# Dot products of the second modulation moved into the third chunk's attention, residual loads ordered behind w_out

**Profile.** The page is one execution under the profiler, slowest core; times in us unless marked ns, Lnnn a source line. Parts: engine busy times, 40 slices in busy tenths (PEclk is TensorE's granted clock), DMA queues, the critical chain, the costliest instruction groups (busy, mean ns, idle before and its releaser), DMA issues.

```text
span 1106.3 us, 15017 instructions; the slowest of 8 cores (1099.3 to 1106.3 us)
## 1 busy us (share of the span) xinstructions
PE 998.2 (90%) x6062; PEld 464.7 (42%) x6062; DVE 570.1 (52%) x996; ACT 449.4 (41%) x615; POOL 269.2 (24%) x272
## 2 busy tenths in 40 slices
PE   1276768899999999999969899999999999999998
PEld 0143334444444444444424344444444444444443
DVE  4358888854655666688317973223422225322244
ACT  2446776857888877765113351110011110011100
POOL 3025354455434445310213431000000000000000
PEclk9988889899999999999989999999999999999999
DMA  9994110164454646966993507222042220022034
GB/s 235 283 219 115 27 22 1 22 92 60 59 85 59 81 66 90 192 175 182 257 252 70 145 8 106 38 38 38 1 68 39 38 39 18 1 39 39 1 134 171
DMA packets 38598, 99.71 MB, mean 90 GB/s; under 512 B 2944, under 2 KB 7936, under 8 KB 36224
## 3 DMA queue, kind: packets, MB, share of 16 engines
q0 software_dynamic: 25760, 45.32, 28.1%
q1 hardware_dynamic: 12768, 53.42, 14.8%
HBM read 135.66 MB, written 8.39 MB: 130 GB/s over the span
## 4 chain that ended last, share of the span: by engine, by line
PE 72%; DMA 11%; DVE 10%; ACT 3%; issue 1%; POOL 1%; SPq 0%; DVEq 0%; POOLq 0%; ACTq 0%
PE psall L1128 25%; PE psall L1142 14%; PE psall L863 12%; PE psall L570 6%; DMA wo<-w_out 4%; PE psall L699 3%; PE psall L669 3%; DMA m1f<-mod 3%; PE psall L1067 2%; DVE h2T L1096 2%; PE psall L756 2%; DMA xsth<-xT 2%; PE psall L610 1%; DMA stg<-mod 1%; DVE stg L912 1%
## 5 line engine op out<-in xcount | busy, mean ns | idle before, releaser
L1128 PE MATMUL psall<-h2T,wu 128*128 128x512 bf16 x1408 | 305.0, 379 | 2.0 <-DVE actT L1132 1.4
L1128 PEld LDWEIGHTS psall<-h2T,wu 128*128 128x128 bf16 x1408 | 137.6, 98 | 168.5 <-DVE actT L1132 1.9
L1131 ACT ACTIVATE sil<-psall 128x512 f32<-128x512 f32 x88 | 52.5, 597 | 349.8 <-PE psall L1128 342.1
L1132 DVE TENSOR_TENSOR actT<-psall,sil 128x512 bf16<-128x512 f32 x88 | 60.7, 691 | 230.1 <-PE psall L1128 227.5
L672 ACT ACTIVATE pT<-psall 128x1024 bf16<-128x1024 f32 x160 | 160.2, 1024 | 30.2 <-PE psall L669 20.6
L1142 PE MATMUL psall<-actT,wd 128*128 128x512 bf16 x704 | 152.4, 379 | 0.0
L1145 DVE SCALAR_TENSOR_TENSOR xacc<-psall,dotc,xacc 128x512 f32<-128x512 f32 x96 | 72.1, 751 | 80.0 <-PE psall L1142 80.0
L1142 PEld LDWEIGHTS psall<-actT,wd 128*128 128x128 bf16 x704 | 68.9, 98 | 83.0
L359 POOL DMA_DIRECT2D wu<-w_up_p x22 | 15.8, 720 | 275.6 <-PE psall L1128 275.6
L863 PE MATMUL psall<-hT,rg 128*128 128x512 bf16 x320 | 75.8, 380 | 1.0 <-ACT csc L885 0.9
L570 PE MATMUL psall<-hT,wq 128*128 128x512 bf16 x256 | 60.9, 382 | 0.6 <-DVE ta L580 0.5
(11 more groups left out here) (169 smaller groups left out, 1348.8 us busy)
## 6 DMA issues: line engine op xcount, KB each, us to landing
stg<-mod SPq DMA_DIRECT2D x32, 512.0 KB, 4.4
rg<-w_c POOLq DMA_DIRECT2D x60, 256.0 KB, 4.6
wu<-w_up_p POOLq DMA_DIRECT2D x22, 512.0 KB, 5.4
m1f<-mod SPq DMA_DIRECT2D x8, 1024.0 KB, 29.9
xacc<-xT SPq DMA_DIRECT2D x4, 2048.0 KB, 16.8
out<-xacc SPq DMA_DIRECT2D x32, 256.0 KB, 2.2
cw<-w_c POOLq DMA_DIRECT2D x6, 768.0 KB, 16.8
xsta<-xT SPq DMA_DIRECT2D x2, 2048.0 KB, 16.0
```

The costliest lines, as they stand in the source:

```text
L1128: T.op("pe", lambda e, k=k, ab=ab: e.matmul(ps[bs + ab], lhsT=wu[us][:, ab, k, :], rhs=h2T[:, k, cc * 512:(cc + 1) * 512], start=(k == 0), ...
L1132: T.op("dve", lambda e: e.tensor_tensor(out=actT[:, fi, cc * 512:(cc + 1) * 512], in0=ps[bs + 1], in1=sil[si][:], op=ALU.mult), reads=[PS( ...
```

**Starting point.**

| what | before |
|---|---|
| time, median of 3 runs (lowest to highest) | 1108.11 us (1107.03 to 1109.01) |
| profiled execution: its own time | 1107.89 us |
| profiled execution: span of the slowest core | 1106.3 us |
| PE busy | 998.2 us (90%) |
| DVE busy | 570.1 us (52%) |
| ACT busy | 449.4 us (41%) |
| POOL busy | 269.2 us (24%) |
| dot products on DVE (L912) | 32, 41.7 us, mean 1308 ns |
| residual loads (xacc<-xT) | 4 of 2048 KB, median 16.8 us from issue to landing |
| chain that ended last: DMA wo<-w_out | 4% of the span |

**Task.**

```python
sh1, sc1, g1, sh2, sc2, g2 = split(silu(c) @ mod_w + mod_b, 6)   # (B, D) each
h = modulate(rms_norm(x, norm1_g), sh1, sc1)
proj = h @ w_in                                # q | k | v | pooling channels | gate logits
attn = window_attention(q, k, v, kc, vc, sink) # +-128 tokens and 256 context keys
mix = (ga * (attn @ w_attn_proj) + gp * (pool @ w_pool_proj)) @ w_out
x = x + g1 * mix
h = modulate(rms_norm(x, norm2_g), sh2, sc2)
a, b = split(h @ w_up, 2)
x = x + g2 * ((silu(a) * b) @ w_down)
```

**Patch.** The ring of weight loads has six slots in place of eight; the freed 4 KB become a first buffer for blocks of mod_w. With it silu(c) is computed at unit 16 in place of 24, two dot products are recorded in each of the units 16 to 23, three in every two units of 24 to 31 (three more buffers are added there, four in all), and the last four beside the merge of chunk 3. Before, eight were recorded in units 24 to 31 and 24 beside the merge of chunk 3. The four residual loads are made to wait until w_out has landed. In the second norm the product with the root is now always on VectorE, and the scale and shift after it may go to ScalarE or VectorE; before, the product could go to GpSimd or VectorE, and the scale and shift was on VectorE.

```diff
@@ -829,8 +829,8 @@
         r = rnext[0]
         rnext[0] += 1
         cc, j, p = rseq[r]
-        t = T.tile(kb(157.75 + 2 * ((r + 4) % 8)), [128, 8, 128], BF16, "rg%d" % r)
-        dma("pool", t[:].rearrange("p k n -> p (k n)"), c1wd[j, p], ("rg%d" % r,), "rg%d" % (r % 8))
+        t = T.tile(kb(157.75 + 2 * ((r + 4) % 6)), [128, 8, 128], BF16, "rg%d" % r)
+        dma("pool", t[:].rearrange("p k n -> p (k n)"), c1wd[j, p], ("rg%d" % r,), "rg%d" % (r % 6))
         ring[(cc, j, p)] = (t, "rg%d" % r)
 
     cwr = [None] * 8
@@ -904,11 +904,13 @@
 
         return [g_p, w_p, g_a, w_a]
 
-    dots = []
+    dots_n = [0]
 
     def dot(i):
-        sg, sgk = stg[i % 2], ("stg%d" % (i % 2),)
-        dma("sp", sg[:], mod2d[i], sgk, "stg%d" % (i % 2))
+        u = dots_n[0] % len(stg)
+        dots_n[0] += 1
+        sg, sgk = stg[u], ("stg%d" % u,)
+        dma("sp", sg[:], mod2d[i], sgk, "stg%d" % u)
         T.op("dve", lambda e: e.scalar_tensor_tensor(out=sg[:], in0=sg[:], scalar=0.5, in1=crep[:], op0=ALU.mult, op1=ALU.mult,
                                                      accum_out=dotc[:, i // 8, i % 8:i % 8 + 1]),
              reads=[sgk, ("crep",)], writes=[sgk, ("dotc", i)], cost=1.35)
@@ -960,7 +962,7 @@
         load_wpl()
 
     def rings():
-        for _ in range(8):
+        for _ in range(6):
             ring_load()
 
     fill = {}
@@ -988,13 +990,15 @@
         if ui == 24:
             for j in range(2, 8):
                 c1_load(j)
-            stg = [T.tile(kb(197.75 + 4 * i), [128, D], F32, "stg%d" % i) for i in range(2)]
+            stg += [T.tile(kb(193.75 + 4 * i), [128, D], F32, "stg%d" % (i + 1)) for i in range(3)]
+        if ui == 16:
+            stg = [T.tile(kb(169.75), [128, D], F32, "stg0")]
             crep = T.tile(kb(189.75), [128, D], F32, "crep")
             dma("sp", crep[:], crepd, ("crep",), "crep")
-            T.op("act", lambda e: e.activation(out=stg[1][:], in_=crep[:], func=AF.Tanh, scale=0.5), reads=[("crep",)], writes=[("stg1",)],
+            T.op("act", lambda e: e.activation(out=stg[0][:], in_=crep[:], func=AF.Tanh, scale=0.5), reads=[("crep",)], writes=[("stg0",)],
                  cost=1.06, tab="th")
-            T.op("dve", lambda e: e.scalar_tensor_tensor(out=crep[:], in0=stg[1][:], scalar=1.0, in1=crep[:], op0=ALU.add, op1=ALU.mult),
-                 reads=[("crep",), ("stg1",)], writes=[("crep",)], cost=1.3)
+            T.op("dve", lambda e: e.scalar_tensor_tensor(out=crep[:], in0=stg[0][:], scalar=1.0, in1=crep[:], op0=ALU.add, op1=ALU.mult),
+                 reads=[("crep",), ("stg0",)], writes=[("crep",)], cost=1.3)
         st, s = b_scores(*units[ui]) if ui < 32 else (None, [noop] * 5)
         p0, p1, ptail = b_pv(prev, ui) if prev is not None else (noop, noop, noop)
         n = len(fill[ui])
@@ -1007,8 +1011,12 @@
             for g in seg:
                 g()
         T.bias = 0
+        if 16 <= ui < 24:
+            dot(2 * ui - 32)
+            dot(2 * ui - 31)
         if 24 <= ui < 32:
-            dot(ui - 24)
+            for d in range(16 + 3 * (ui - 24) // 2, 16 + 3 * (ui - 23) // 2):
+                dot(d)
         prev = st
 
 
@@ -1017,7 +1025,8 @@
     xacc = [T.tile(kb(91.25 + 16 * i), [128, 8, 512], F32, "xacc%d" % i) for i in range(4)]
 
     def load_xacc(cc):
-        dma("sp", xacc[cc][:], xTd[:, 4096 * cc:4096 * (cc + 1)].rearrange("p (k n) -> p k n", k=8), ("xacc%d" % cc, "x"), "xacc%d" % cc)
+        dma("sp", xacc[cc][:], xTd[:, 4096 * cc:4096 * (cc + 1)].rearrange("p (k n) -> p k n", k=8), ("xacc%d" % cc, "x"), "xacc%d" % cc,
+            after=[("wo",)])
 
     rot = [0]
 
@@ -1035,8 +1044,8 @@
         if i == 5:
             load_xacc(2)
             load_xacc(3)
-        for d in range(4 + 4 * i, 8 + 4 * i) if i < 7 else ():
-            dot(d)
+        if i < 5:
+            dot(27 + i)
     dot_fin(1)
     dot_fin(2)
     dot_fin(3)
@@ -1092,10 +1101,14 @@
         ti = tctr[0] % 3
         tctr[0] += 1
         tk = ("tmp%d" % ti,)
-        tt_any(tmp[ti][:], xacc[cc][:, k, :], r[:], ALU.mult, [("xacc%d" % cc, k), rk], [tk], 1.3, 0.68)
-        T.op("dve", lambda e: e.tensor_scalar(out=h2T[:, k, cc * 512:(cc + 1) * 512], in0=tmp[ti][:], scalar1=dotc[:, 2, k:k + 1],
-                                              scalar2=dotc[:, 1, k:k + 1], op0=ALU.mult, op1=ALU.add),
-             reads=[tk, ("dotc", 16 + k), ("dotc", 8 + k)], writes=[("h2T", cc, k)])
+        T.op("dve", lambda e: e.tensor_tensor(out=tmp[ti][:], in0=xacc[cc][:, k, :], in1=r[:], op=ALU.mult),
+             reads=[("xacc%d" % cc, k), rk], writes=[tk])
+        dst = h2T[:, k, cc * 512:(cc + 1) * 512]
+        T.op(None, None, reads=[tk, ("dotc", 16 + k), ("dotc", 8 + k)], writes=[("h2T", cc, k)], alts={
+            "act": (lambda e: e.activation(out=dst, in_=tmp[ti][:], func=AF.Identity, scale=dotc[:, 2, k:k + 1],
+                                           bias=dotc[:, 1, k:k + 1]), 0.81),
+            "dve": (lambda e: e.tensor_scalar(out=dst, in0=tmp[ti][:], scalar1=dotc[:, 2, k:k + 1], scalar2=dotc[:, 1, k:k + 1],
+                                              op0=ALU.mult, op1=ALU.add), 0.65)})
 
     late = []
     for cc in range(4):
```

**Estimate beforehand.** The prediction took TensorE to bound the kernel where the change acts, but for two places. Its terms, 12 + 4.5 - 2.5, gave about 14 us off, 1094 us, 8 times in 10 between 1088 and 1102.

**Outcome.** Change in run time: +0.2%.

The change made no gain: after, the changed kernel, took 1110.78 us against 1107.72 us for before (medians of 15 runs each), a ratio of 1.002 with an interval of 1.0011 to 1.003. The profiled execution of after took 1107.49 us, one of its shortest, so its trace shows the two kernels about level and not the last 3 us.

A forecast was written before the change was run, and what follows sets the result against it.

The forecast's parts named there:

- Holding the residual loads: After chunk 3's merge: w_out lands at 542 to 550, before the merge ends; wait and slow restart, some 12 us, go.
- The w_out stage: Late dots and second norm crowd VectorE there; with most dots earlier and scale and shift shared, 4 to 5 us gained.
- the restart at the low clock: First four matmuls after the wait for w_out take 1.86 us, about twice the usual; counted within the 12 us.
- The price in the third chunk: Third chunk's attention: sixteen dots add 21 us to VectorE; only 2 to 3 us charged for blocked evictions and shorter ring.
- the neighbour: Stretch after the third chunk: VectorE 65.87 of 86 us with dots, TensorE still 85.49; grounds for charging 2 to 3 us.
- The strongest way to the other side: Dots delay third chunk's softmax division and q work: 21 us on TensorE's path against 16.5 gained, 1112.6 us; slower 0.06.

**Why the prediction was wrong.**

It forecast 1094 us: 12 us from the wait for w_out, 4.5 us from the w_out stage, less 2.5 us of cost. Measured were 1110.78 us against 1107.72, ratio 1.002. The gains came; the cost was 16.5 us (medians of the cores).

**Holding the residual loads: right.** The prediction had w_out land in 16 to 23 us once it was alone, and TensorE's wait of 10.26 us vanish. The load took 15.9 us on the profiled slowest core instead of 49.3, and on every core the wait (6.4 to 10.7 us) is gone. Besides 8 MB of residual, four or five blocks of mod_w (2 to 2.5 MB) were under way together with w_out in before and none in after; no run put the hold back alone, so their share in this is not known.

**The w_out stage: right, and undersized.** Some 6 us were forecast for the restart at the low clock and for VectorE, freed of late dots and of part of the second norm. From the first w_out matmul to the end the cores took 521.4 us in place of 530.6: 9.2 us. On the slowest core TensorE's waits there fell from 5.3 to 0.2 us, and the granted clock of the first 8.5 us is 1.00 where it was 0.82. Which part of the change brings how much was not separated; with all dots recorded from unit 24 on this stretch took 521.6 us too.

**The price in the third chunk: the step that failed.** The prediction charged 2 to 3 us for 16 more dots there and a shorter ring. From one mark before the dots (near 330 us) to the w_out stage, the wait for w_out left out, the cores needed 250.7 us where they had needed 234.2 (medians): 16.5 us more, 13 to 19 by core. That is the main cause of the measured outcome: the dots were moved off the end of one stretch into the middle of another that TensorE bounds, and what they and the smaller ring cost there is as much as the change gains. TensorE's idle time in this stretch rose from 0.9 to 15.5 us, 10.3 us of it for VectorE and 3.4 for a weight of the ring; the rest of the 16.5 us, about 2 (an estimate, 16.5 less 14.6), goes with the lower clock after such waits. Runs take hold of two parts.

1. *Where the dots stand in VectorE's order.* TensorE was idle for 7.5 to 10.8 us from 320 to 440 us, against 0.4 to 1.6; most of that was waiting for VectorE, above all for the softmax division. With one number of the scheduler changed, so that the same dots stand later in VectorE's order, that idle time fell to 2.8 to 4.1 us, the whole stretch by 7.0 us, and the kernel took 1097.2 us (one execution; before on that chip: 1106.95). Two things make a badly placed dot dear. VectorE's order is fixed before the run, and with a single buffer it stood 5 to 17 us in that window for blocks that had not landed. And a dot reads two operands from SBUF: met by a run of GpSimd's sums, it took up to 5.0 us in place of 1.22, and its mean in the window was 1.60 to 1.89 us by core. Cutting the loads alone or the work alone, order unchanged, gave back 4.3 and 3.7 us of the stretch.
2. *The ring of six.* With the dots all late, eight slots gave no wait for a merge weight; six gave one of 2.7 to 3.9 us on each of the four cores compared and made the stretch 0.5 to 7.8 us longer, 5.0 by the median. In the changed kernel that wait was 2.6 to 5.5 us on seven cores and absent on one; it stayed when the early blocks' loads were cut to nearly nothing. Around that point six weight loads of 768 KB go into the same queue, and the ring's loads land 25 us after their issue. That is no effect of the change: before they took 22.5 us at the same place (4.6 is the median of the whole kernel), but with eight slots no matmul waited. Two slots less are two loads less in hand. Behind its wait of 5.5 us the changed kernel's eight matmuls took 3.57 us where such a group takes 1.89; the granted clock of 460 to 480 us was 0.83, a part of it at the lower of the two levels. No run had the early dots with eight slots, so it is not shown that the two parts simply add up.

The misreading was of the neighbour. The prediction took the next stretch, VectorE busy 65.87 of 86 us with dots in it and TensorE full, as proof that dots are cheap. In that stretch GpSimd was busy 16.55 of 86 us; in the third chunk it was busy 50.42 of 100. The dots of the kernel before, in the quiet stretch, took 1.34 us on average on core 0; in the third chunk they took 1.89. The difference stood in the same two rows, and it was not read. GpSimd is not the whole of it, though: with all dots from the quiet stretch on, at 1.34 to 1.37 us each, TensorE still lost some 10 us against before (the next paragraph).

**The strongest way to the other side** was put at all 21 us of the dots' work on TensorE's path, 1112.6 us. The mechanism was right in part: the dots did hold up the softmax division (TensorE waits 5.8 to 7.6 us for it, by core, where it waited 0.4 to 0.6), and VectorE's copies out of PSUM for the merge and the pooling; but waits for VectorE took 10.3 us more and not 21, and the rest of the 16.5 us is mostly the ring's and the clock's. That 1112.6 us lies near the measured time is in part luck: the cost was smaller than 21 us, the gain (6.4 to 10.7 us of waiting and 9.2 us behind it) mostly larger than 16.5, and the slowest of the eight cores came out some 3 us further behind the median core than before. That the cost can't be avoided just by keeping the dots late is shown as well: with all of them recorded from unit 24 on and eight slots the kernel took 1098.4 us (before on the same chip: 1106.95), the same stretch took 243.9 us, 9.7 more than before without its wait, and TensorE idled 7.9 us from 440 to 564 us.

What stays open: by the medians of the eight cores of the profiled executions after is 2.6 us shorter (1102.4 for 1105.0), yet the timed runs are 3 us longer. The time is that of the slowest core. In the executions with cores listed the slowest one was 1108.8 us and the median core 1102.7 in after, against 1105.6 and 1102.7 for the kernel before, timed apart from after. So the cores lie further apart in after, as the 13 to 19 us above show; why some lose more stays open.

**What to carry to other kernels.**

Work that is cheap by its busy share is dear where it stands in an engine's fixed order ahead of an operation that the bounding engine waits for: read the rows of the stretch it moves into, GpSimd's share among them, and not the engine's mean of a neighbouring stretch. Place such work for the landing times that the trace shows (4.9 us by the median for a block in the changed kernel, 8.7 near 450 us), not for the scheduler's, which reckoned with 3.8 us for a block alone; more buffers for the early blocks should help in the same way, but no run tried them. Memory taken from a prefetch ring is paid for where the ring is deepest in use, behind large loads of the same queue.

**What the runs showed of the hardware.**

A VectorE operation with two SBUF inputs that meets a run of GpSimd operations can be held until the whole run is over. All 16 dots of the changed kernel that began inside GpSimd's run of four operations (two on each core, near 375 and 436 us) ended 1.09 us behind the run; of the dots cut to 256 columns all 16 ended 0.3 us behind it, 4.43 us for an operation of 0.39 us. VectorE's operations with one input in PSUM in the same window kept their length (the gated product, L900, took 688 ns on average in before and 685 in after, core 0). The Trainium skill, page "SBUF — State Buffer", section "Who interferes with whom", says that a VectorE instruction with two SBUF inputs contends with a GpSimd instruction that reads SBUF, that the first to issue has the shared ports for the whole instruction, and that the other blocks fully. The trace agrees, and in these cases goes further: the loser did not get its turn between one GpSimd instruction and the next.

It is no rule, though. Of 29 dots of the changed kernel that began inside one of two to four GpSimd operations standing back to back, and not in the last of them, 22 ended behind the last and seven got their turn behind the first. One of the seven (VectorE and GpSimd, core 0):

```profile
346.62 1.72 DVE L914 SCALAR_TENSOR_TENSOR stg<-stg,crep 128x1024 f32<-128x1024 f32 x1 [0.21 <-DMA stg<-mod]
```

```profile
345.76 1.50 POOL L363 TENSOR_TENSOR hT<-csc,csc 128x512 bf16<-128x512 f32 x1
347.22 2.25 POOL L363 TENSOR_TENSOR qT<-ta,sroot 128x512 bf16<-128x512 f32 x1
```

The dot ends at 348.34, 1.08 us behind the first sum, and now the second sum is the longer one: 2.25 us where 1.26 is its length in the run of four. What decides which of the two goes first stays open.
